# Index heads woven with key blocks: in runs of four heads instead of evenly spread

**Trace summary.** The page is one execution under the profiler, slowest core; times in us unless marked ns, Lnnn a source line. Parts: engine busy times, 40 slices in busy tenths (PEclk is TensorE's granted clock), DMA queues, the critical chain, the costliest instruction groups (busy, mean ns, idle before and its releaser), DMA issues.

```text
span 1088.0 us, 19046 instructions; the slowest of 8 cores (1074.6 to 1088.0 us)
## 1 busy us (share of the span) xinstructions
PE 982.9 (90%) x6370; PEld 534.9 (49%) x6370; DVE 565.8 (52%) x1445; ACT 531.8 (49%) x1144; POOL 185.8 (17%) x339
## 2 busy tenths in 40 slices
PE   4786899999999888899999978888889989798999
PEld 2453554444666555577777633333334434243443
DVE  3575756622133565533343246988797888412122
ACT  2585755432333100144654329999899997500000
POOL 1253541100000000012221002330203011120000
PEclk9998999999999999999999989999999999898999
DMA  9868249630234532389999126000000001097443
GB/s 211 245 172 239 80 86 159 127 68 1 39 60 79 98 70 48 51 145 168 169 168 175 21 40 116 1 1 1 1 2 1 1 1 40 0 159 209 135 130 106
DMA packets 26349, 98.46 MB, mean 90 GB/s; under 512 B 4841, under 2 KB 6897, under 8 KB 20497
## 3 DMA queue, kind: packets, MB, share of 16 engines
q0 software_dynamic: 9792, 59.05, 32.1%
q1 hardware_dynamic: 16466, 38.21, 11.8%
HBM read 145.49 MB, written 10.81 MB: 144 GB/s over the span
## 4 chain that ended last, share of the span: by engine, by line
PE 75%; DVE 8%; ACT 7%; DMA 7%; issue 3%; POOL 0%; SPq 0%; ACTq 0%; DVEq 0%; POOLq 0%
PE ps L792 24%; PE ps L755 11%; PE ps L1028 9%; DMA t<-xall 7%; PE ps L945 6%; PE ps L974 4%; PE ps L732 3%; PE ps L957 3%; PE ps L958 2%; PE ps L999 2%; PE ps L1002 2%; ACT t L1615 2%; PE ps L876 1%; DVE t L1394 1%; PE ps L853 1%
## 5 line engine op out<-in xcount | busy, mean ns | idle before, releaser
L792 PE MATMUL ps<-t,t 128*128 128x384 bf16 (+1 forms) x1920 | 299.7, 315 | 0.0
L792 PEld LDWEIGHTS ps<-t,t 128*128 128x128 bf16 x1920 | 185.8, 99 | 96.3 <-issue 6.3
L1615 ACT ACTIVATE t<-ps 128x512 bf16<-128x512 f32 (+1 forms) x304 | 151.9, 571 | 9.6 <-PE ps L974 6.5
L1394 DVE TENSOR_SCALAR_CACHE_REDUCE t<-t,t 128x512 bf16<-128x512 f32 (+6 forms) x98 | 151.5, 1546 | 3.4
L1028 PE MATMUL ps<-t,t 128*128 128x512 bf16 (+1 forms) x576 | 127.5, 384 | 4.9 <-DVE t L1429 4.9
L755 PE MATMUL ps<-t,t 128*128 128x512 bf16 x576 | 130.0, 379 | 0.0
L945 PE MATMUL ps<-t,t 128*128 128x512 bf16 (+1 forms) x304 | 109.2, 369 | 19.8 <-ACT t L1615 18.2
L974 PE MATMUL ps<-t,t 128*128 128x512 bf16 (+1 forms) x304 | 107.5, 373 | 4.5 <-DVE t L1413 4.5
L1630 ACT ACTIVATE t<-ps 128x512 bf16<-128x512 f32 x144 | 85.8, 597 | 22.2 <-PE ps L1002 19.5
L1028 PEld LDWEIGHTS ps<-t,t 128*128 128x128 bf16 (+1 forms) x576 | 55.3, 97 | 76.9 <-issue 11.6
L1429 DVE TENSOR_TENSOR t<-ps,t 128x512 f32<-128x512 f32 (+1 forms) x36 | 24.9, 691 | 123.1 <-PE ps L1028 103.7
(11 more groups left out here) (203 smaller groups left out, 1247.8 us busy)
## 6 DMA issues: line engine op xcount, KB each, us to landing
t<-w_f POOLq DMA_DIRECT2D x20, 1024.0 KB, 12.9
t<-xall SPq DMA_DIRECT2D x17, 1024.0 KB, 7.3
t<-w_q POOLq DMA_DIRECT2D x4, 2048.0 KB, 18.7
t<-w_out POOLq DMA_DIRECT2D x4, 2048.0 KB, 22.1
t<-xall SPq DMA_DIRECT2D x32, 256.0 KB
y_own<-t SPq DMA_DIRECT2D x32, 256.0 KB
t<-w_kv POOLq DMA_DIRECT2D x4, 592.0 KB, 22.6
v_own<-t SPq DMA_DIRECT2D x8, 128.0 KB, 4.6
```

The costliest lines, as they stand in the source:

```text
L792: ins = pe.matmul(ps[bk][:, 0:nn], lhsT=Wf[l % NF][:, kt, sub * 128:(sub + 1) * 128], rhs=xnT_own[:, kt, c0:c0 + nn], start=kt == 0, stop= ...
L1394: chain(v.tensor_scalar(out=junk[:, 0:nk], in0=X, scalar1=bis[:, 6:7], scalar2=None, op0=ALU.is_ge, op1=ALU.add, accum_out=bis[:, 7:8]))
L1615: ac.activation(out=Rh[k % 6][:, 0:ncol], in_=ps[(0, 1, 7)[k % 3]][:, 0:ncol], func=AF.Relu)._wait_ge(s_qk, k + 1).then_inc(s_rl, 1)
```

**Old kernel.**

- time, median of 3 runs: 1092.2 us
- profiled execution, its time: 1089.84 us
- its span, slowest core (range of cores): 1088.0 us (1074.6 to 1088.0)
- PE busy: 982.9 us (90%)
- DVE busy: 565.8 us (52%)
- ACT busy: 531.8 us (49%)
- stretch 660 to 920 us, ACT busy in each 20 us: 15.57 to 19.15 us
- L1615 ReLU of a head, 512 wide: x256, mean 606 ns
- L1630 exponential of a slot: x144, mean 597 ns

**Computes.**

```python
dots = einsum("bthd,bld->bthl", qi, ki)            # 16 index heads x 64
s = einsum("bth,bthl->btl", wi, relu(dots))        # weighted sum over index heads
s = where(k_pos <= q_pos, s, -inf)
_, idx = top_k(s, 256)                             # per query
logits = einsum("btkgd,btnkd->btkgn", qg, k_sel) * 128 ** -0.5
o = einsum("btkgn,btnkd->btkgd", softmax(logits), v_sel)
y = x + concat([o * silu(z_attn), conv_mixer]) @ w_out
```

**Change tried.** Slots are now put into the order only behind every fourth head (j = 3, 7, 11, ...), all those that are due by then. Before, each was put in behind the head at which it fell due. The work, the buffers and the waits are the same, and the count of slots behind each fourth head is the same in both. By the formula a phase has these numbers of heads and slots: p=0 48 and 4, p=1 48 and 8, p=2 64 and 16, p=3 64 and 24, p=4 48 and 32, p=5 32 and 28, p=6 0 and 20, p=7 0 and 12.

```diff
         for j, k in enumerate(steps):
             ATT_ORDER.append(("head", k))
-            while done < (j + 1) * nslots // len(steps):
+
+            while j % 4 == 3 and done < (j + 1) * nslots // len(steps):
                 add_slot(p, done)
                 done += 1
             if k % 16 == 15:
                 ATT_ORDER.append(("chunk", k // 16))
```

**Predicted.** Heads were taken as bound by ScalarE and slots by TensorE. Run stalls, bare turns and adjacent slots, less gains at chunk ends, sum to +11 us, taken as +7 for overlap: 1099.5 us, range 1092.5 to 1106.

**After the run.** Change in run time: +0.86%.

The changed kernel took 1101.05 us (median of 4 runs) against 1091.4 us (4 runs). Without that execution the ratio is 1.0086, 95% interval 1.0066 to 1.0106, so the kernel became slower by about 9.4 us: less than 1%, but clear of the noise. The experiments are compared by the lengths of their phases.

The account below looks back on a forecast made before the run.

Parts of the forecast that it names:

- Two engines neck and neck, so runs of one kind stall: Mid attention stage: runs of heads or slots outlast the PSUM banks; four heads with two or three slots lose 0.25 us.
- The price of a ReLU: On ScalarE, two ReLUs back to back take 1.08 us, so 0.54 us each, and an exponential was taken as the same.
- The 2.5 us forecast for phase 3: Phase 3: 8 runs with two slots each cost 2.5 us, since ScalarE was said to have no slack there.
- Phases 4 and 5, forecast at 3 and 2 us for their runs: Stalls of TensorE inside runs: 12 runs in phase 4 cost 3 us, 8 runs in phase 5 cost 2 us.
- A bare turn shows 0.8 us, five times, 3 us in all: Chunk turns of phases 4 and 5: without a slot some 0.8 us show at five turns, 3 us counting narrow chunks.
- Adjacent slots in the middle of a phase, where the output is copied, cost 0.43 us each: Phases 4 and 5: two group ends get adjacent slots, 0.43 us each, on top of 3.5 us already lost there.
- Two chunk ends that had no slot gain one, 0.35 us each: At two chunk ends without a slot before, one is gained, saving 0.35 us each.
- The phase whose order stays keeps its time: Phase 2 keeps its order, and no cost was forecast for it.
- Part of the sum overlaps with present waits: Some stalls overlap with existing ones, 8.5 us at the weighted sums, so +7 us was taken in place of +11.
- The other side: Rival: TensorE's waits at the sums are mostly chunk ends that grouped slots now cover; 1089 us, faster given 0.10.

**Why the prediction was right, and which of its terms were not.**

**The main cause.** The change made the kernel 9.4 us slower because slots (a key block's four matmuls) no longer stand where TensorE has to wait for ScalarE. The attention stage grew by 10.4 us. Phases 4 and 5, which have the most slots for their heads, lost 8.0 us of it. 4.0 us of these are chunk turns, where 16 heads have been summed into one bank and the first weighted sum of the next 16 waits 1.0 to 1.1 us for that bank's copy and a ReLU, and the starts of the two phases: with slots put back behind a chunk's first three heads the two phases became 4.0 us shorter, and the even weave with those slots taken away 4.0 us longer. The other 3.9 us are the runs of four themselves, with waits of 0.05 to 0.08 us at wide heads (512 keys) and 0.3 us at narrow ones (256 keys). With results used one step later in the same order the waits under 0.15 us in these phases fell from 3.17 to 0.51 us, so the wide ones come from too little distance between making and using; the narrow heads' share was measured, but its cause not tested. Phase 3, the third with runs, added 1.3 us, and a fall of TensorE's clock at the start of phase 2 added 1.2 us.

**Two engines neck and neck, so runs of one kind stall.** Right, though "next to no gaps" was said of a stretch in which TensorE had no row for 1.5 of 20 us. The run of four heads and three slots was forecast to lose 0.25 us and lost 0.21 us (4.52 us for 20 matmuls); with four slots it was 0.29 us (5.46 us for 24 matmuls, 5.17 back to back). The Trainium skill, "Perfetto Trace Analysis", section "Optimization Strategy", says that a kernel whose most-contended engine changes over time may gain by interleaving the regimes. This trace agrees: phase 4 took 49.5 us with heads and slots evenly woven and 53.8 us in runs.

**The price of a ReLU.** Wrong. The prediction halved the 1.08 us of two back-to-back ReLUs and took 0.54 us for each. On core 7 of the changed kernel four of them take 2.06 us, and one activation alone 0.60 us, so each further one adds (2.06 - 0.60) / 3 = 0.49 us:

```profile
830.35 2.06 ACT L1616 ACTIVATE t<-ps 128x512 bf16<-128x512 f32 x4
832.42 0.60 ACT L1631 ACTIVATE t<-ps 128x512 bf16<-128x512 f32 x1
```

ScalarE thus had more slack than the prediction gave it. The 2.5 us forecast for phase 3 were 1.3 us, as much as TensorE's waits under 0.15 us grew there (0.84 us before, 2.19 us after); that the price is the reason was not tested. Phases 4 and 5, forecast at 3 and 2 us for their runs, gave 1.8 and 2.1 us.

**A bare turn shows 0.8 us, five times, 3 us in all.** Right in kind and a little small: 1.0 to 1.1 us at each of three turns inside the two phases, where 0.25 to 0.31 us stood before, and 0.7 to 0.8 us more at each of the two phase starts; with the slots put back behind a chunk's first three heads 4.0 us went.

**Adjacent slots in the middle of a phase, where the output is copied, cost 0.43 us each.** Wrong in sign. The first values behind that copy waited 1.27 and 1.36 us in phases 4 and 5 before and 1.05 us each in the changed kernel. The 3.5 us read as lost there belong to phases 3, 4 and 5 together, not to 4 and 5.

**Two chunk ends that had no slot gain one, 0.35 us each.** Right. The last sum of a chunk waited 0.51 us in phase 1 and in phase 4 before, and neither wait is there in the changed kernel.

**The phase whose order stays keeps its time.** Wrong. Phase 2 has its slots behind every fourth head in both kernels, yet took 51.2 us in place of 50.0 us, in all eight cores. The granted clock was at half for some 3 us at its start, behind a wait of 2.2 us that is the same in the kernel before, where the clock held. With the runs of four in phase 1 alone, phase 2 took 51.2 us in seven of the eight cores.

**Part of the sum overlaps with present waits.** Wrong in size: 4 us were taken off a sum of 11 us, and the attention stage grew by 10.4 us. The waits of before that became shorter in phases 4 and 5 come to about 1.3 us (0.51 us at the outputs' copies, 0.51 us at a chunk's end, 0.31 us at a slot's values behind it). That the loss reaches the end was right: core 7's stage grew by 10.4 us and its span by 10.3 us.

**The other side.** The prediction's rival, that the grouped slots cover most of the waits at the sums, did not come true: of these waits only the 0.51 us at chunk ends were covered, and TensorE's idle time ahead of the sums rose from 19.8 to 23.7 us.

**Luck.** That 1099.5 us lies so near to 1101.05 us is in part luck. The kind of the loss and its main terms were right, but phase 3 and the adjacent slots were put too high, the turns too low and the clock's fall at nothing. These errors nearly cancel in the sum of 11 us; the discount of 4 us, which no run bears out in that size, then took the forecast away from the measured time.

**What to carry to other kernels.**

When two engines take turns, count at each hand-over what else the first engine still has in its queue; the filler belongs where the wait is (the turn of an accumulation bank, the start of a phase), and bunching it elsewhere leaves that wait bare even when totals are the same. Try using a result one step later in the program where the buffers allow it: here the even weave with later use took 237.9 us for phases 1 to 6 in place of 250.1 us, and its profiled execution 1081.13 us in place of 1089.84, though the scatter of its whole times does not let them confirm the gain. Measure such waits by the distance between starts, as rows longer than their spacing hide them.

**What the runs showed of the hardware that was not expected.**

The length of a wait does not alone decide whether TensorE's clock falls behind it. In the kernel before, TensorE waits 2.2 us at the start of phase 2 and again at the start of phase 3; in all eight cores the granted clock stayed at full behind the first wait and fell to half for some 3 us behind the second. With runs of four in phase 1, and the same wait, it fell at the start of phase 2 as well: in all eight cores of the changed kernel, in seven of eight where phase 1 alone had runs, and in seven of eight of the kernel with runs of four but slots kept behind a chunk's first three heads. So the order of the work ahead matters, but it does not decide alone either, as the same order gave both outcomes. With results used one step later, where the wait at the start of phase 2 was 1.9 us, no core's clock fell in phases 1 to 6, in either order. The Trainium skill, "TensorE: Matmul & The Clock Gate", section "Part 1: The HAM clock gate (the "warmup" mystery)", names two states of this clock, 1.2 and 2.4 GHz, set by how busy the array has been. The trace agrees as to the levels: with the granted clock at half, starts lay 0.43 us apart in place of 0.2155 us. Why the runs of phase 1 bring the fall, and not in every core, is left open.

ScalarE's activations overlap their neighbours: an activation's row of 128x512 lasts 0.60 us alone, and four ReLUs in a row 2.06 us together.
